# The mLSTM core's masked sample keys and queries: made by pairs on both row halves, and by GpSimd

## The edit

`kz` is now made for two batches at once: the weighted keys of the sample stand on rows 0 to 63 and again on rows 64 to 127, and a table `batch_pairs` keeps on the lower half the even and on the upper half the odd batch of a pair. The mask is then 128 rows of 4x256 elements in place of 64 rows of 8x256. The second copy of the weighted keys is written by VectorE, once for all heads, and the values are copied to the upper rows by a DMA. The key-value products go in the order of `sample_block`, which alternates between the row halves. Both masks, `qz` and `kz`, are made by GpSimd, in an order of its own, with the waits that VectorE had; the product of the sample's output also waits for the column `n` that VectorE puts into the state.

```diff
...
     n_rows = A.take(DH)
     nT_in, nT_out = A.take(2, NB * H), A.take(2, H + NB * H)
     decm, decB = A.take(NB, H), A.take(NB, H)
-    kz = A.take(NB, DH, at=0)
+    kz = A.take(NB // 2, DH, at=0)
     names = ("small loads0 loads1 stored stored_h0 stored_h1 absolute lf_in lf_done b_done a_done own act_own diagA bcA mx diagM "
              "w_en diagW picked bcM bcW scores kturned expo wkd masked dwT probs qh kw y ycopied kv C_new var root ydone "
              "yturned hm qz kz decm dec_done dec_in n_turned n_in n_out n_out_turned n_out_rows n_col ml "
-             "y_s ys_copied kv_s Cs_new").split()
+             "y_s ys_copied kv_s Cs_new v_twice n_put").split()
     S = {x: sem("p4_" + x) for x in names}
     C_dram = I["state_C"].rearrange("b h (e p) v -> h p b e v", p=P)
     C_out = O["C_s"].rearrange("b h (e p) v -> h p b e v", p=P)
...
     def kv_bank(i):
 
         return bank[4 + i % 4][:, 0:NE]
+
+    def sample_block(i):
+
+        return 2 * (i // 4) + i % 2, i // 2 % 2
 
     def of(c, prompt, sample):
         return sample if c == NCH else prompt
...
         def _(pool):
             for s in env["finished"]:
                 pool.sem_clear(s)
+            pool.wait_ge(S["qh"], 1)
+            for h in range(H):
+                if h:
+                    pool.wait_ge(S["y_s"], h)
+                pool.tensor_tensor(qz, qh_s[:, h].unsqueeze(2).to_broadcast([P, 2, NB, NS]),
+                                   T["batch_cols"].rearrange("p (b t) -> p b t", b=NB).unsqueeze(1).to_broadcast([P, 2, NB, NS]),
+                                   ALU.mult).then_inc(S["qz"], 1)
+                if h == 0:
+                    pool.wait_ge(S["kw"], 2)
+                else:
+                    pool.wait_ge(S["kv_s"], 2 * NB * h)
+                pool.tensor_tensor(kz, mid(kw_s[:, h, :], NB // 2, P, NB // 2, DH), bc(T["batch_pairs"], P, NB // 2, DH),
+                                   ALU.mult).then_inc(S["kz"], 1)
 
         @block.sync
         def _(sp):
...
                 for e in range(2):
                     sp.dma_start(Cs[:, h % 2, :, e, 0:DH], C_dram[h][:, :, e, :]).then_inc(S[f"loads{h % 2}"], 16)
             sp.dma_start(n_rows[0:NB * H, :], I["state_n"]).then_inc(S["small"], 16)
+            sp.dma_start(v[NS:P, NCH], v[0:NS, NCH]).then_inc(S["v_twice"], 16)
             for s in range(NB):
                 sp.dma_start(m_prev[s * TS:(s + 1) * TS, 1, :], I["state_m"][s:s + 1, :].broadcast_to([TS, H])).then_inc(S["small"], 16)
             load(0)
...
                     dve.wait_ge(S["kv"], 2 * H * c)
                 for half in range(2):
                     dve.wait_ge(S["kturned"], 2 * f + half + 1)
-                    dve.tensor_tensor(of(c, kw, kw_s)[0:n, 2 * half:2 * half + 2], bank[4 + half][0:n, :].rearrange("p (h e) -> p h e", h=2),
-                                      bc(of(c, wkd, wkd_s)[0:n, 2 * half:2 * half + 2], n, 2, DH), ALU.mult).then_inc(S["kw"], 1)
+                    ins = dve.tensor_tensor(of(c, kw, kw_s)[0:n, 2 * half:2 * half + 2], bank[4 + half][0:n, :].rearrange("p (h e) -> p h e", h=2),
+                                      bc(of(c, wkd, wkd_s)[0:n, 2 * half:2 * half + 2], n, 2, DH), ALU.mult)
+                    if sample:
+                        ins = dve.tensor_tensor(kw_s[NS:P, 2 * half:2 * half + 2], bank[4 + half][0:n, :].rearrange("p (h e) -> p h e", h=2),
+                                          bc(wkd_s[0:n, 2 * half:2 * half + 2], n, 2, DH), ALU.mult)
+                    ins.then_inc(S["kw"], 1)
 
             def weighed_scores(c):
                 n = rows(c)
...
 
 
                 dve.wait_ge(S[f"loads{h % 2}"], 32 * (h // 2 + 1))
-                dve.tensor_copy(Cs[:, h % 2, :, :, DH].rearrange("p b e -> p e b"), n_in_v[:, :, :, h])
-                if h:
-                    dve.wait_ge(S["y_s"], h)
-                dve.tensor_tensor(qz, qh_s[:, h].unsqueeze(2).to_broadcast([P, 2, NB, NS]),
-                                  T["batch_cols"].rearrange("p (b t) -> p b t", b=NB).unsqueeze(1).to_broadcast([P, 2, NB, NS]),
-                                  ALU.mult).then_inc(S["qz"], 1)
-
-            def sample_k(h):
-                if h:
-                    dve.wait_ge(S["kv_s"], 2 * NB * h)
-                dve.tensor_tensor(kz[0:NS], mid(kw_s[0:NS, h, :], NB, NS, NB, DH), bc(T["batch_rows"][0:NS], NS, NB, DH),
-                                  ALU.mult).then_inc(S["kz"], 1)
+                dve.tensor_copy(Cs[:, h % 2, :, :, DH].rearrange("p b e -> p e b"), n_in_v[:, :, :, h]).then_inc(S["n_put"], 1)
 
             def add_odd(h):
 
...
                 dve.wait_ge(S["y_s"], h + 1)
                 if h < H - 1:
                     add_odd(h)
-                for s in range(NB):
-                    for e in range(2):
-                        dve.wait_ge(S["kv_s"], 2 * NB * h + 2 * s + e + 1)
-                        dve.scalar_tensor_tensor(out=Cs[:, h % 2, s, e], in0=Cs[:, h % 2, s, e],
-                                                 scalar=decB[:, s, h:h + 1], in1=kv_bank(2 * s + e),
-                                                 op0=ALU.mult, op1=ALU.add).then_inc(S["Cs_new"], 1)
+                for i in range(2 * NB):
+                    s, e = sample_block(i)
+                    dve.wait_ge(S["kv_s"], 2 * NB * h + i + 1)
+                    dve.scalar_tensor_tensor(out=Cs[:, h % 2, s, e], in0=Cs[:, h % 2, s, e],
+                                             scalar=decB[:, s, h:h + 1], in1=kv_bank(i),
+                                             op0=ALU.mult, op1=ALU.add).then_inc(S["Cs_new"], 1)
                 dve.wait_ge(S["Cs_new"], 2 * NB * (h + 1))
                 dve.tensor_copy(n_out_v[:, :, :, h], Cs[:, h % 2, :, :, DH].rearrange("p b e -> p e b")).then_inc(S["n_col"], 1)
 
...
             state_weights(0)
             sample_q(0)
             mask_and_weigh(0)
-            sample_k(0)
 
             for c in range(NCH - 1):
                 diag_a(c + 1)
...
                 normalise(c)
                 mask_and_weigh(c + 1)
                 keep_h(c)
-                sample_k(c + 1)
             weighed_scores(NCH - 1)
             add_odd(H - 1)
             divide(NCH)
...
             def sample_output(h):
 
                 pe.wait_ge(S["qz"], h + 1)
+                pe.wait_ge(S["n_put"], h + 1)
                 pe.wait_ge(S["ml"], h + 2)
                 pe.wait_ge(S["dec_in"], 1)
                 pe.matmul(sample_y[0], prob_s[0:NS, h], v[0:NS, NCH, h, :], start=True, stop=False)
...
             def sample_products(h):
 
                 pe.wait_ge(S["kz"], h + 1)
-                for s in range(NB):
-                    for e in range(2):
-                        i = 2 * s + e
-
-                        if i < 4:
-                            pe.wait_ge(S["C_new"], 2 * H * (h + 1) - 3 + i)
-                        else:
-                            pe.wait_ge(S["Cs_new"], 2 * NB * h + i - 3)
-                        pe.matmul(kv_bank(i), kz[0:NS, s, e * P:(e + 1) * P], v[0:NS, NCH, h, :],
-                                  start=True, stop=True).then_inc(S["kv_s"], 1)
+                pe.wait_ge(S["v_twice"], 16)
+                for i in range(2 * NB):
+                    s, e = sample_block(i)
+                    lanes = slice(s % 2 * NS, (s % 2 + 1) * NS)
+                    if i < 4:
+                        pe.wait_ge(S["C_new"], 2 * H * (h + 1) - 3 + i)
+                    else:
+                        pe.wait_ge(S["Cs_new"], 2 * NB * h + i - 3)
+                    pe.matmul(kv_bank(i), kz[lanes, s // 2, e * P:(e + 1) * P], v[lanes, NCH, h, :],
+                              start=True, stop=True).then_inc(S["kv_s"], 1)
 
             def turn_h(c):
                 n = rows(c)
```

## The computation

```python
def step(carry, inp):
    C, n, m = carry
    qi, ki, vi, ii, fi = inp
    ...
    sc = jnp.einsum('bhtd,bhsd->bhts', qi, ki) * dw
    num = jnp.einsum('bhts,bhsv->bhtv', sc, vi) + w_prev[..., None] * jnp.einsum('bhtd,bhdv->bhtv', qi, C)
    den = jnp.sum(sc, axis=-1) + w_prev * jnp.einsum('bhtd,bhd->bht', qi, n)
    h = num / jnp.maximum(jnp.abs(den), jnp.exp(-m_t))[..., None]
    ...
    wk = jnp.exp(b[..., -1:] - b + ii - m_new[..., None])
    dec = jnp.exp(b[..., -1] + m - m_new)
    C_new = dec[..., None, None] * C + jnp.einsum('bhsd,bhsv->bhdv', ki * wk[..., None], vi)
    n_new = dec[..., None] * n + jnp.einsum('bhs,bhsd->bhd', wk, ki)
    return (C_new, n_new, m_new), h
```

## Baseline

| what | before |
|---|---|
| time, median of 3 runs | 2387.74 us (2383.43 to 2388.71) |
| the profiled execution's own time | 2384.23 us |
| its span | 2382.4 us |
| PE busy | 1822.7 us (77%) |
| DVE busy | 1526.2 us (64%) |
| ACT busy | 999.3 us (42%) |
| POOL busy | 665.5 us (28%) |
| 472.6 to 509.0 us: DVE busy, PE busy | 32.74 us, 29.88 us of 36.40 us |
| 509.0 to 543.0 us: DVE busy, PE busy | 28.56 us, 28.82 us of 34.00 us |
| 543.0 to 578.0 us: DVE busy, PE busy | 29.60 us, 30.14 us of 35.00 us |
| 578.0 to 606.0 us: DVE busy, PE busy | 22.39 us, 17.15 us of 28.00 us |

### Its profile

One profiled execution on the slowest core, in us unless ns is written; L12 is line 12 of the kernel. 1 busy time (PEld: TensorE's weight loads), 2 busy tenths in 40 slices (PEclk: granted clock), 3 DMA queues, 4 the chain that ended last, 5 costly groups with the idle time before them and its releaser, 6 DMA issues.

```text
span 2382.4 us, 29650 instructions
## 1 busy us (share of the span) xinstructions
PE 1822.7 (77%) x10264; PEld 1012.4 (42%) x10264; DVE 1526.2 (64%) x3510; ACT 999.3 (42%) x2544; POOL 665.5 (28%) x608
## 2 busy tenths in 40 slices
PE   7987799888697688888888887677666666666665
PEld 5765786566696455555554343331111111111110
DVE  3138353388454777776788876677766676666754
ACT  3231223211344455656545654445443444343443
POOL 0014000000000343344433344443433443434431
PEclk9989889899798899999999898886766776767766
DMA  5241522232753799999999999999999999999996
GB/s 162 75 124 39 159 62 73 72 100 82 248 169 107 308 415 414 415 416 415 414 408 413 406 410 419 418 419 418 417 422 421 420 407 421 421 417 420 413 416 273
DMA packets 168139, 741.27 MB, mean 311 GB/s; under 512 B 16001, under 2 KB 46789, under 8 KB 94136
## 3 DMA queue, kind: packets, MB, share of 16 engines
q0 software_dynamic: 82944, 604.02, 61.4%
q1 hardware_dynamic: 85048, 135.40, 17.0%
HBM read 719.55 MB, written 16.66 MB: 309 GB/s over the span
## 4 chain that ended last, share of the span: by engine, by line
DMA 39%; PE 14%; ACT 8%; DVE 5%; issue 2%; POOL 0%; ACTq 0%; POOLq 0%; DVEq 0%
DMA lower<-in_experts,upper 38%; PE bank L2364 8%; PE bank L1895 6%; DVE lower L2212 3%; DMA upper<-in_experts,upper 1%; ACT upper L2287 1%; ACT upper L2283 1%; ACT L2280 1%; PE bank L1892 1%; ACT upper L2280 1%; ACT L2266 1%; ACT upper_w_split L1689 0%; DVE upper_w_split L1774 0%; PE bank L2334 0%; DVE upper L2212 0%
## 5 line engine op out<-in xcount | busy, mean ns | idle before, releaser
L2364 PE MATMUL bank<-lower,upper 64*64 64x512 f32 x4016 | 711.5, 794 | 351.3 <-ACT upper L2287 350.1
L2212 DVE SCALAR_TENSOR_TENSOR lower<-lower 128x1024 f32<-128x1024 f32 x502 | 614.3, 1224 | 339.5 <-DMA lower<-in_experts,upper 338.3
L2140 POOL DMA_INDIRECT lower<-in_experts,upper x502 | 548.1, 1092 | 796.7 <-PE bank L2364 767.7
L1895 PEld LDWEIGHTS bank<-upper_x_split,upper_w_split 128*128 128x128 f32 x2688 | 394.2, 203 | 191.1 <-issue 106.5
L1895 PE MATMUL bank<-upper_x_split,upper_w_split 128*128 128x320 f32 (+1 forms) x2688 | 436.9, 319 | 49.9 <-DVE upper_w_split L1774 38.7
L2364 PEld LDWEIGHTS bank<-lower,upper 64*64 64x64 f32 x4016 | 128.4, 159 | 813.4 <-ACT upper L2287 776.1
L2280 ACT ACTIVATE upper<-upper 128x1 f32<-128x1 f32 x576 | 115.7, 201 | 617.4 <-DVE lower L2212 525.9
L2140 POOL DMA_INDIRECT upper<-in_experts,upper x74 | 80.6, 1090 | 717.8 <-DVE upper L2194 577.6
L271 PE MATMUL bank<-upper_w_split,upper_x_split 128*128 128x512 f32 (+1 forms) x912 | 215.7, 399 | 11.4 <-DVE upper_w_split L253 11.4
L2287 ACT ACTIVATE upper<-lower,upper 128x64 f32<-128x64 f32 x576 | 200.4, 348 | 19.1
L2283 ACT ACTIVATE upper<-upper 128x1 f32<-128x1 f32 x576 | 169.7, 295 | 54.6 <-ACT upper L2280 1.8
(11 more groups left out here) (263 smaller groups left out, 1803.8 us busy)
## 6 DMA issues: line engine op xcount, KB each, us to landing
upper<-in_w_in SPq DMA_DIRECT2D x40, 512.0 KB, 3.7
lower<-in_w_pq SPq DMA_DIRECT2D x64, 256.0 KB
lower<-in_w_in SPq DMA_DIRECT2D x64, 256.0 KB
lower<-in_w_in SPq DMA_DIRECT2D x24, 512.0 KB, 3.6
upper<-in_state_C SPq DMA_DIRECT2D x8, 1024.0 KB, 7.7
out_C_s<-upper SPq DMA_DIRECT2D x16, 512.0 KB, 4.1
lower<-in_experts,upper POOLq DMA_INDIRECT x502, 16.0
lower<-in_x_prompt SPq DMA_DIRECT2D x8, 512.0 KB, 7.8
```

Of the source, the lines that this page charges most:

```text
L1895: ins = pe.matmul(self.bank(g, j)[:, 0:n], w[:, j * P:(j + 1) * P], self.xs[:, xp, k, 0:n], **flags)
L2140: pool.indirect_dma_start(ring[place(n)], None, I["experts"], bass.IndirectOffsetOnAxis(numbers[:, g, k:k + 1], 0)).then_inc(arrived[place ...
L2212: dve.scalar_tensor_tensor(out=u, in0=u, scalar=1.0, in1=xn2[:, tile_of(g), :], op0=ALU.mult, op1=ALU.mult, accum_out=dots[:, g % 2, k:k + ...
L2364: ins = pe.matmul(sums_of(c)[i][j * QUAD:(j + 1) * QUAD, :], diag[half, n % NDIAG, :], ring[place(n)][half, D + j * GRP:D + (j + 1) * GRP] ...
```

## Forecast, written ahead of the run

VectorE was taken to set the order in the mLSTM core, TensorE's queue taking over without the masks. Gains 6.3 + 2.2 less 1.3, 2 and 0.5 make about 5 us: 2382.7 us, range 2376 to 2389.

## Timing with the edit

Run time went down by 0.57%.

| what | before | after |
|---|---|---|
| time, median | 2387.74 us (5 runs, 2383.43 to 2390.66) | 2374.73 us (5 runs, 2371.55 to 2376.16) |
| ratio of the times, 95% interval | | 0.9943 (0.9932 to 0.9954) |
| span of the profiled execution | 2382.4 us | 2369.8 us |
| mLSTM core, first load of the state n to the store of n | 161.21 us | 149.19 us |
| its start, to the second spreading of the gates | 32.65 us | 30.85 us |

A forecast was written before the change was run, and what follows sets the result against it.

The forecast's parts named there:

- The main cause: mLSTM core: four key masks of 2.27 us and four query masks of 1.22 leave VectorE, 14 us in all.
- The step that failed: Core loops: the key mask gives only 0.80 us, TensorE's wait for VectorE; 2.0 us for each of two loops with the query mask.
- The picture of the prediction: Core loops: with the masks gone, TensorE's own queue takes over, finishing the sample's output before spreading the next chunk's gates.
- In the third loop the step: Third loop of the core: both masks moved off VectorE give about 2.3 us.
- The start: Start of the core: a wait of 2.19 us goes, but the two new VectorE copies add 1.3 us.
- hold-ups: Core: VectorE products slowed beside GpSimd, about 2 us, and small loads delayed by the new DMA copy, 0.5 us.
- The new DMA copy: DMA queue: the new copy of the values may delay the small loads by 0.5 us.
- GpSimd in VectorE's way: Behind each key mask and once at the start, a 128x512 VectorE product slows: four times 0.8 us, partly idle, about 2 us.
- GpSimd's own time: GpSimd in the core: about 2.5 us for a 128x1024 mask, with some ten microseconds of room, so nothing ends late.
- The last step: After the core: later stages begin behind a barrier, so the gain of about 5 us should pass through to the end.
- The rival that was named: Core: GpSimd slows VectorE's four normalisation steps per chunk, some 0.8 us each, giving 2392 us; chance of slower 0.10.

## Looking back

### Why the prediction had the direction and not the size

The kernel was forecast to get 5 us faster, to 2382.7 us, with 2376 as the lower bound; it took 2374.7. The main cause is the one that was named: GpSimd takes the two masks, 1.22 and 2.27 us for each head, off VectorE, which sets the order of the work in the mLSTM core. The core has a start, three loops and an end; a loop ends where TensorE spreads the next chunk's gates over the rows, the last one at the last chunk's output. The core went from 161.2 to 149.2 us, and its three loops from 98.4 to 87.8 us; the loops did so again in a second trace of each kernel. With both masks put back on VectorE, and only the pairs left, the loops took 95.0 us (about 1.8 us of them because one loop had a half-clock stretch on TensorE) and the core 157.4 us. So GpSimd's part is 7.2 of the 10.5 us that the loops gained, or 5.4 without that stretch. The other 5 us are the pairs': the key mask, half as long by pairs (128x1024 in place of 64x2048), gives 1.06 us a loop, TensorE's clock 1.4 us in one loop, and shorter state updates 0.6 us.

What failed, by size:

- **The step that failed: the key mask was to give only the 0.80 us for which TensorE had waited for VectorE, because TensorE's own queue would then end last.** It took TensorE's queue at the length that the trace before showed, and there TensorE was running its transposes (the turning of a chunk's output) at a granted clock of 0.52. At full clock that queue (the transposes and then the sample's output) is about 1.6 us shorter, and so the whole key mask fits in the gap. With TensorE kept busy by products that nobody reads in the kernel before, and nothing else altered, this queue ran at full clock and TensorE's wait for VectorE was 2.38 us in place of 0.80, more than the key mask's 2.27. In the changed kernel the idle time ahead of the transposes is 1.87 us in place of 2.68 and the clock stays at 1.00, in both of its traces. The masks gave 3.3, 3.3 and 2.9 us in the three loops (the measured 4.7, 3.1 and 2.7, less 1.4 in loop 1 for the clock and 0.3, 0.15 and 0.15 for the state updates, plus 0.35 for GpSimd's hold-up), where 2.0, 2.0 and 2.3 were forecast: 3.3 us of the miss. The picture of the prediction does exist: with the query mask alone put back on VectorE, one loop ran its transposes at a clock of 0.50, and VectorE was ready 2.9 us before TensorE spread the gates.
- **In the third loop the step was right and its number wrong.** There TensorE was at full clock before as well, and its wait for VectorE was 1.68 us. With the query mask's 1.22 that makes 2.9 us, which is what came out; the forecast had 2.3, without saying from which wait.
- **TensorE's clock in the first chunk's outputs was not in the sum.** It was 0.66 behind an idle time of 2.19 us and is 1.00 without it: 1.4 us, and the kernel before gained the same 1.4 us in that loop when TensorE was kept busy there.
- **The start was forecast at 0.4 us, hold-ups counted apart, and gave 1.8, or 1.35 in the second pair of traces.** Up to the first chunk's spreading of the gates the core lost 1.0 us (1.6 in the second trace) with the two new copies, and then gained 2.8 (3.0). The new DMA copy, put at 0.5 us, cost nothing: the first VectorE copy that waits for the small loads behind it began 6.34 us after the first load, against 6.32.
- **GpSimd in VectorE's way was put at about 2 us; it is about 1.1 in the loops.** Not the product of 128x512 was caught, but a small copy ahead of it: 1.16 us in place of 0.18. More than half of this fell into idle time, and 0.35 us a loop remains: from the copy to the next VectorE instruction that reads TensorE's result 1.68 us went by in place of 1.33. With the key mask alone put back on VectorE the copy took 0.18 us again, and the first two loops lost 0.8 us each and not 1.2, which is the same 0.4 seen from the other side. The Trainium skill ("SBUF — State Buffer", section "Who interferes with whom") says that a VectorE instruction that uses both of its ports for one tensor, as a copy can, contends with GpSimd for the pair of ports that they share, and that whichever issues first has the pair for its whole length while the other is blocked. The trace agrees: GpSimd's mask ran from 492.03 to 493.92, and the copy that had begun at 492.80 ended at 493.96. GpSimd's own time had been put at 2.5 us from four products in 5.40 us, which makes 2.7; its masks took 2.35 us and 1.89 to 2.40 us, and ended nothing late.
- **The state updates got 0.15 to 0.55 us shorter for each head**, which was left out; with only the pairs left of the change they take the same 6.4 us.
- The last step, that what the core gains passes through to the end because later stages begin behind a barrier, held only as far as the scatter lets one see: 12.0 us in the core came with 13.0 us by the medians, but in the second pair of traces 10.2 us in the core came with 7.2 us in the time. What follows the core differed by up to 4.6 us between the eight traces of all kernels, so the microsecond outside the core can't be laid to the change. The rival that was named, GpSimd slowing VectorE's normalisation steps, did not come about: these four take 1.38 us together before and after.

Together: 3.3 us for the masks, 1.4 for the clock in one loop, 1.4 at the start, 0.9 for the hold-ups, 0.6 for the updates and 1.0 outside the core, less 0.3 at the end, are the 8.3 us between the forecast sum of 4.7 and the measured 13.0. Of this, 0.5 us at the start and the 1.0 us outside the core are luck as far as the second traces show, and at the end the core's first trace was 1.4 us luckier than its second.

What stays open: whether the clock holds in the changed kernel's loops because the idle time there is short, or because of where it falls. Both of its traces show full clock behind 1.87 us, but the kernel with only the pairs left kept it in one loop behind 2.67 us, and the one with the query mask back on VectorE behind 3.01 us.

### What to carry to other kernels

A wait in the trace is the difference of two chains, each at the clock that it had in that trace: before a gain is cut down to a wait of 0.80 us, look at the granted clock of the engine that waits, since a TensorE at half clock hides the slack that it would have at full clock. Filling TensorE's idle time is worth something only where the slow stretch lies on the path; elsewhere, as here, the idle time can turn up in another place, and the slow clock with it. And a product that another engine can make with about ten microseconds to spare was better taken off the engine that sets the order, even at twice its duration (2.35 us against 1.22); what it cost was the one small copy that it held up.

### What the runs showed of the hardware

- The length of an idle time does not alone decide TensorE's clock. Ahead of the same transposes, idle times of 2.67 and 2.68 us in two loops of one kernel were followed by 1.09 and 1.97 us for the eight transposes, and 3.00 and 3.01 us in another by 1.97 and 1.09. A wait of 2.31 us was followed by half clock in one execution of the changed kernel, and one of 2.32 us by full clock in another. The Trainium skill ("TensorE: Matmul & The Clock Gate", section "What's actually happening") says that the window in which the clock gate's monitor looks at activity runs freely and does not begin anew when a kernel starts. The two traces of the changed kernel, alike in their loops and different at the end, would fit that, but no run here shows it.
- GpSimd's time for a 128x1024 product of f32 was not one figure: 2.35 us for the query mask, 1.89 us for the key mask in the loops and 2.40 us for the same mask at the start, where VectorE products ran beside it. Whether the company or the layout makes the difference no run here separates.
- A VectorE product of 64x32 took 1.55 us in place of 0.17 beside GpSimd's mask at the start, where VectorE would have waited for TensorE in any case: its wait there fell from 2.13 to 0.76 us.
